# Value stage: who makes the low parts of weights and value blocks, and how far ahead the gate products are made

## What was changed

GpSimd no longer splits value blocks (st_lo) in the value stage. It makes wt_lo of every block instead, and goes on gathering rows. VectorE makes st_lo of every value block, where it made one in four, and no wt_lo. VectorE makes the product w_f two blocks ahead of the row that it adds, where it was one, and ScalarE rounds it two ahead as well. w_f may be overwritten once wt_lo of two blocks before is made; for that the count of wt_l begins at 2.

```diff
@@ -439,6 +439,7 @@
         step = Steps(pool, pool_step)
         pool.sem_inc(st_l[1], 1)
         pool.sem_inc(wc_lo, PRIME)
+        pool.sem_inc(wt_l, PRIME)
         pool.sem_inc(ln_tail, 1)
         n_a, n_b, n_c = 9, 7, 4
         n_mix = 2
@@ -657,30 +658,31 @@
                     pool.sem_inc(waited, 1)
                 gather_rows(v_row[:, k], idx_v[:, half, k:k + 1], v_rows_all, s_vrow[k])
 
-            def rest_value(i, o):
-
-                if o % 4 != 0:
-                    rest_block(4 * i + (QB + EB) // 2 + (o + 2) // 2, o % 2)
+            def share(b, s):
+
+                pool.wait_ge(wt_h, EB * l + b + 1)
+                nc.gpsimd.tensor_tensor(wt_lo[:, s], w_f[:, s], wt_hi[:, s].bitcast(F32), ALU.subtract).then_inc(wt_l, 1)
 
             pool.wait_ge(g_tok, TN // GRP * (l + 1) + OH_G)
             pool.sem_inc(waited, 1)
             numbers_v(0, 0)
-            for k in range(VRING):
-                gather_v(0, 0, k, first=True)
+            for b in range(VRING):
+                gather_v(0, 0, b, first=True)
+                if b < 2:
+                    share(b, b)
             with pool.Fori(0, EB // 8 - 1) as i:
                 for part in range(2):
                     g = 2 * i + 1 + part
                     numbers_v(g, 1 - part)
                     for k in range(VRING):
-                        rest_value(i, 4 * part + k)
+                        share(8 * i + 4 * part + k + 2, k % 2)
                         gather_v(g, 1 - part, k)
-            last_i = EB // 8 - 1
-            numbers_v(2 * last_i + 1, 1)
+            numbers_v(EB // 4 - 1, 1)
             for k in range(VRING):
-                rest_value(last_i, k)
-                gather_v(2 * last_i + 1, 1, k)
-            rest_value(last_i, VRING)
-            rest_value(last_i, VRING + 1)
+                share(EB - 6 + k, k % 2)
+                gather_v(EB // 4 - 1, 1, k)
+            for b in range(EB - 2, EB):
+                share(b, b % 2)
             norm_tail(1)
 
 
@@ -909,12 +911,12 @@
                 act.wait_ge(st_used, ST_PER * l + QB + EB + b + 1)
                 nc.scalar.copy(wt_hi[:, s], w_f[:, s]).then_inc(wt_h, 1)
 
-            round_gated(0, 0)
+            for b in range(2):
+                round_gated(b, b)
             with act.Fori(0, EB // 2 - 1) as i:
                 for s in range(2):
-                    round_gated(2 * i + s + 1, 1 - s)
+                    round_gated(2 * i + s + 2, s)
                     round_block(i + (QB + EB) // 2 + 1, s)
-            round_gated(EB - 1, 1)
             deviation(1)
 
 
@@ -1318,13 +1320,19 @@
             def gated(b, s):
                 i = (b - s) // 2
                 dve.wait_ge(s_gh[s], (EB // 2 * l + i + 1) * 32)
-                dve.wait_ge(g_ev, TN // GRP * (l + 1) + RING)
+                dve.sem_inc(waited, 1)
+                dve.wait_ge(wt_l, EB * l + b + 1)
                 nc.vector.tensor_tensor(w_f[:, s, 0:T_D], g_in[:, s], h_in[:, s, 0:T_D], ALU.mult)
                 nc.vector.tensor_tensor(
                     w_f[:, s, T_D:TN].rearrange("p (w o t) -> p w o t", w=2, o=1), g_stage[:, :, ds(b, 1), :],
                     h_in[:, s, T_D:TN].rearrange("p (w o t) -> p w o t", w=2, o=1), ALU.mult).then_inc(wt_f, 1)
-                dve.wait_ge(wt_h, EB * l + b + 1)
-                nc.vector.tensor_tensor(wt_lo[:, s], w_f[:, s], wt_hi[:, s].bitcast(F32), ALU.subtract).then_inc(wt_l, 1)
+
+            def rest_value(b, s):
+
+                dve.wait_ge(st_h, ST_PER * l + QB + EB + b + 1)
+                nc.vector.tensor_tensor(st_lo[:, s].rearrange("p c f -> p (c f)"), st_raw[:, s],
+                                        st_hi[:, s].rearrange("p c f -> p (c f)").bitcast(F32),
+                                        ALU.subtract).then_inc(st_l[s], 1)
 
             def add_row(b, r):
 
@@ -1334,19 +1342,23 @@
                 nc.vector.scalar_tensor_tensor(out=acc, in0=v_row[:, r], scalar=w_sp[:, ds(b, 1)], in1=acc,
                                                op0=ALU.mult, op1=ALU.add).then_inc(v_acc, 1)
 
-            def four(b, size):
-
-                for k in range(size):
-                    gated(b + k + 1, (k + 1) % 2)
-                    if k == 0:
-                        rest_block(QB + EB + b + 2)
-                    add_row(b + k, k)
-
-            gated(0, 0)
+            dve.wait_ge(g_ev, TN // GRP * (l + 1) + RING)
+            dve.sem_inc(waited, 1)
+            def two(b, r):
+
+                for k in range(2):
+                    gated(b + k + 2, k)
+                    rest_value(b + k + 2, k)
+                    add_row(b + k, r + k)
+
+            for b in range(2):
+                gated(b, b)
             with dve.Fori(0, EB // 4 - 1) as i:
-                four(4 * i, 4)
-            four(EB - 4, 3)
-            add_row(EB - 1, VRING - 1)
+                two(4 * i, 0)
+                two(4 * i + 2, 2)
+            two(EB - 4, 0)
+            for b in range(EB - 2, EB):
+                add_row(b, b % VRING)
 
             for tb in range(TB + 1):
                 if tb < TB:
@@ -1636,7 +1648,7 @@
             def gather(i, s, final=False):
 
                 pe.wait_ge(st_l[s], ST_PER // 2 * l + (QB + EB) // 2 + i + 1 + 1)
-                pe.wait_ge(wt_l, EB * l + 2 * i + s + 1)
+                pe.wait_ge(wt_l, EB * l + 2 * i + s + 1 + PRIME)
                 v_hi = st_hi[:, s].rearrange("p c f -> p (c f)")
                 v_lo = st_lo[:, s].rearrange("p c f -> p (c f)")
                 for d in range(DB):
```

## What the kernel has to compute

```python
def chunk(xc):
    ...
    gates = jax.nn.softmax(cand_s, axis=-1)
    ue = jnp.take(u, experts, axis=0)
    ve = jnp.take(v, experts, axis=0)
    act = jax.nn.gelu(jnp.einsum('chkd,cd->chk', ue, xc), approximate=False)
    return jnp.einsum('chk,chkd->cd', gates.astype(xc.dtype) * act, ve)
```

## The kernel as it stood

| | before |
|---|---|
| median of 3 runs | 3881.47 us (3877.14 to 3884.13) |
| the profiled execution: time / span | 3890.68 / 3888.9 us |
| busy share of the span: PE, PEld, DVE, ACT, POOL | 87%, 76%, 73%, 36%, 50% |
| value stage, 1600 to 1700 us, busy: DVE, ACT, POOL | 83.46, 30.22, 57.22 us |
| L593, GpSimd st_lo, 1550 to 1850 us | x47, mean 2422 ns |
| L802, ScalarE st_hi, 1550 to 1850 us | x61, mean 1046 ns |
| L910, ScalarE wt_hi, 1550 to 1850 us | x61, mean 513 ns |
| L1323, VectorE, second part of w_f | x61, mean 389 ns |
| L1327, VectorE wt_lo | x61, mean 558 ns |

### Its profile

One profiled execution on the slowest core, in us unless ns is written; L12 is line 12 of the kernel. 1 busy time (PEld: TensorE's weight loads), 2 busy tenths in 40 slices (PEclk: granted clock), 3 DMA queues, 4 the chain that ended last, 5 costly groups with the idle time before them and its releaser, 6 DMA issues. The chain is left out here.

```text
span 3888.9 us, 66686 instructions
## 1 busy us (share of the span) xinstructions
PE 3374.8 (87%) x18454; PEld 2943.5 (76%) x18454; DVE 2852.5 (73%) x5617; ACT 1401.9 (36%) x2142; POOL 1956.6 (50%) x1466
## 2 busy tenths in 40 slices
PE   8998986888969888888799989778888798888886
PEld 8877876788969766666598778777788796666664
DVE  1554177899889888888825541878998997888888
ACT  2453342434434333333224533434444343333332
POOL 3434136777613455555444331377775224555554
PEclk9999998999989999999999999889999899999998
DMA  3001236889639687788720012379895486877785
GB/s 147 20 1 60 76 122 234 298 305 313 206 92 229 232 281 279 279 280 281 248 85 12 1 60 82 115 263 307 305 312 170 119 223 238 281 280 280 280 280 192
DMA packets 402479, 765.04 MB, mean 197 GB/s; under 512 B 162400, under 2 KB 261472, under 8 KB 398432
## 3 DMA queue, kind: packets, MB, share of 16 engines
q1 hardware_dynamic: 197088, 462.06, 36.1%
q0 software_dynamic: 73728, 268.47, 18.4%
q10 hardware_dynamic: 131584, 33.56, 4.1%
HBM read 677.98 MB, written 85.98 MB: 196 GB/s over the span
## 5 line engine op out<-in xcount | busy, mean ns | idle before, releaser
L593 POOL TENSOR_TENSOR st_lo<-st_raw,st_hi 128x1024 fp32r<-128x1024 f32 x462 | 1112.8, 2409 | 986.7 <-ACT st_hi L802 983.1
L1384 PE MATMUL ps<-t_hi,st_hi 128*128 128x384 f32 (+1 forms) x2304 | 823.0, 357 | 196.2 <-POOL st_lo L593 189.3
L1386 PE MATMUL ps<-t_hi,st_lo 128*128 128x384 f32 (+1 forms) x2304 | 802.9, 348 | 0.0
L1385 PE MATMUL ps<-t_lo,st_hi 128*128 128x384 f32 (+1 forms) x2304 | 802.8, 348 | 0.0
L802 ACT CAST st_hi<-st_raw 128x1024 fp32r<-128x1024 f32 x544 | 569.5, 1047 | 222.4 <-DMA st_raw<-in_peer_u 129.6
L1384 PEld LDWEIGHTS ps<-t_hi,st_hi 128*128 128x128 f32 x2304 | 441.3, 192 | 250.2 <-POOL st_lo L593 145.3
L1646 PE MATMUL ps<-st_hi,wt_hi 128*128 128x512 f32 x1536 | 505.8, 411 | 137.7 <-DVE wt_lo L1327 127.4
L1646 PEld LDWEIGHTS ps<-st_hi,wt_hi 128*128 128x128 f32 x1536 | 269.9, 188 | 286.6 <-DVE wt_lo L1327 229.0
L1646 PE MATMUL ps<-st_lo,wt_hi 128*128 128x512 f32 x1536 | 478.1, 392 | 0.0
L1646 PE MATMUL ps<-st_hi,wt_lo 128*128 128x512 f32 x1536 | 476.1, 391 | 0.0
L1385 PEld LDWEIGHTS ps<-t_lo,st_hi 128*128 128x128 f32 x2304 | 441.4, 192 | 10.4
(11 more groups left out here) (187 smaller groups left out, 5294.1 us busy)
## 6 DMA issues: line engine op xcount, KB each, us to landing
st_raw<-in_peer_u SPq DMA_DIRECT2D x256, 512.0 KB
st_raw<-in_peer_v SPq DMA_DIRECT2D x256, 512.0 KB
gelu_d<-h_out SPq DMA_DIRECT2D x256, 192.0 KB
h_in<-gelu_d SPq DMA_DIRECT2D x256, 192.0 KB
gates_d<-g_stage ACTq DMA_DIRECT2D x32, 1024.0 KB, 9.9
g_in<-gates_d SPq DMA_DIRECT2D x256, 128.0 KB
w_raw<-in_w_in SPq DMA_DIRECT2D x16, 1168.0 KB, 5.3
st_raw<-in_peer_w_q SPq DMA_DIRECT2D x32, 512.0 KB
```

Source lines behind the costliest of these rows:

```text
L593: nc.gpsimd.tensor_tensor(st_lo[:, s].rearrange("p c f -> p (c f)"), st_raw[:, s], st_hi[:, s].rearrange("p c f -> p (c f)").bitcast(F32), ...
L1384: nc.tensor.matmul(dst, lhs[0], rhs[0], start=first, stop=False)
L1385: nc.tensor.matmul(dst, lhs[0], rhs[1], start=False, stop=False)
L1386: return nc.tensor.matmul(dst, lhs[1], rhs[0], start=False, stop=last)
```

## Measured

Change in run time: +1.0%.

| | before | after |
|---|---|---|
| median | 3881.04 us (3877.14 to 3884.13, 4 runs) | 3920.72 us (3912.75 to 3925.18, 4 runs) |
| ratio to before | | 1.0101, 95% interval 1.0082 to 1.0119 |
| span of the profiled execution | 3888.9 us | 3918.6 us |

What follows compares the result with a forecast made beforehand. TensorE or the DMA was to bound the value stage: 4.36 us a block from TensorE's busy share, taken as 4.43 with the DMA nearly at its limit. Saving 0.43 x 256 = 110 us gave 3771 us, range 3700 to 3850.

Steps and rivals of the forecast that it cites:

- what held the kernel before: Value stage: VectorE's product waits for GpSimd's 2.40 us st_lo, taking 2.63 us instead of 0.42; ScalarE, wt_lo and TensorE wait behind.
- the floor: Value stage after the change: TensorE or the DMA limits, 4.36 us a block from busy share, taken as 4.43 us.
- TensorE's busy share: Value stage: TensorE is busy 4.36 of 4.86 us a block; matmuls back to back would give a little less.
- The DMA term: Value stage loads: 1.38 MB a block, 315 GB/s at 4.36 us, nearly the limit; another stage shows 312 at share 0.92.
- VectorE's work: Value stage, per block: products 0.42 + about 0.3, st_lo 1.23, row 1.28; 3.2 us, 3.5 with gaps, under TensorE's 4.36.
- the chain after a block's end: Value stage: ScalarE needs 0.5 + 1.05 us and VectorE 1.23 us, 2.9 us in all, fitting under one block.
- GpSimd's wt_lo was costed at 0.9 us: Value stage: GpSimd gets 384 columns instead of 1024, by proportion 0.9 us.
- the way to the other side: Value stage: g_in and h_in load behind st_raw; loop closes at 4.95 us a block, about 3905 us; chance of slower 0.08.
- the chance of 0.87: Whole kernel: the chance given to the change making it faster, beside same 0.05 and slower 0.08.

## Looking back

### Why the prediction was wrong

The main cause: VectorE and ScalarE stand in a closed ring, once per block. VectorE's list is product of block b+2, st_lo of b+2, row of b; ScalarE's is wt_hi, then st_hi. The product is made, ScalarE rounds it and only then rounds the value block, VectorE waits 1.64 us for that, makes st_lo, adds the row, and comes to the next product. With the loads issued first, so that none holds it up, one round takes 4.57 us without a collision with GpSimd, and 5.12 us when GpSimd's wt_lo holds up st_lo, as it does in about two blocks of three in the changed kernel. With some waits for loads the mean over the stage was 5.04 us a block, against 4.92 us before, and the kernel went from 3881.04 to 3920.72 us. With only ScalarE's two roundings swapped, the value block first, the ring is open, and so is the load loop told of below; a block takes 4.13 us in steady state and the kernel 3700.61 us, ratio 0.9532 to before.

- Fits the trace, but no run tests it alone: what held the kernel before. The product took up to 2.6 us when GpSimd's 2.4 us subtraction of st_lo ran beside it, and 0.42 us alone; with that subtraction gone from GpSimd it takes 0.419 us in the mean of 59. By the Trainium skill ("SBUF — State Buffer", Who interferes with whom) a VectorE instruction with two SBUF inputs and a GpSimd instruction that reads SBUF share a read interface, and the one that comes second is blocked until the first is done. The traces agree: the product that came second ended 0.28 us after GpSimd did, a little less than the 0.42 us that it takes alone.
- Too high, on the careful side: the floor. A block was forecast at 4.36 us from TensorE's busy share and 4.43 us in the sum. With the ring opened it was 4.13 us, so the forecast of 3771 us was even too slow for a kernel without the ring. The busy share counts more than the matmuls' pace: two start every 0.46 us, the last two before a hole are recorded as 0.61 us long, and the first two after it take 0.55 us to the next. The DMA term was too low as well: 315 GB/s was taken as nearly the limit, and 333 GB/s ran, at DMA share 0.97.
- Wrong, and this step sank the prediction: VectorE's work, 3.2 us a block and 3.5 with gaps, was held against TensorE's 4.36 us, and the chain after a block's end, 0.5 + 1.05 + 1.23 us, was held against one block as well, each by itself. (That chain is 2.8 us; the prediction wrote 2.9.) Both fit alone. But the chain stands inside VectorE's list: while ScalarE makes its 1.56 us of roundings VectorE cannot go on to the row, which it could do at once, and so its period is its work plus the wait. By the prediction's own terms that is 3.2 + 1.55 = 4.8 us, already over the 4.43 us that it took. Measured: 3.2 us + 0.4 us collision + 1.64 us, less 0.2 us of overlaps, 5.05. With the row moved into the wait, VectorE waited 0.4 us for st_hi instead of 1.64.
- Not foreseen: the collision moved. GpSimd's wt_lo was costed at 0.9 us; alone it takes 1.02. In most blocks it begins about 0.4 us ahead of st_lo, because both follow ScalarE's two roundings, and st_lo then takes about 1.7 us instead of 1.23, 1.61 in the mean. With wt_lo cut to a third, st_lo was back at 1.23 us and the kernel took 3883.24 us, level with before (ratio 0.9998). So the ring and the load loop close below it left no gain, and the collision inside the ring made a loss of it.
- Half right: the way to the other side. It named g_in and h_in loaded behind st_raw, a loop of about 6 us of load and 3.9 us of work over two blocks, 4.95 us each and 3905 us. That loop exists: with the row moved alone it closed at 9.66 us (5.9 us to the landed load, 3.75 us of work), 4.83 us a block, and the kernel took 3896.98 us. But in the changed kernel VectorE waited for h_in only 2.7 us in 59 blocks, and with these loads issued first it still took 3902.29 us. It was the second limit, and that 3905 us lies near the measured 3920.72 us is chance. With both removed, the row moved and the loads first, 3699.39 us. The range from 3700 to 3850 us and the chance of 0.87 gave both too little weight, since one closed ring was seen and the other was not looked for.

How many microseconds each of ring, collision and loads has is not settled to the end, since they lie close over each other (5.12 us a round with the collision, 4.83 the load loop, 4.57 the ring without the collision) and removing one shows the next. No run took away the collision and the load loop together; 4.57 us a block, 0.35 less than before, would give about 3790 us (an estimate). That the ring comes first in the changed kernel is shown: it stands, with its wait of 1.64 us, when the loads or the collision are taken away, and the time then falls by 18 or 37 us only. Where ring and load loop are both open it falls by 220 us, once by ScalarE's order and once by VectorE's and SyncE's.

### What to carry to other kernels

When work moves between engines, don't only compare each engine's sum with the bottleneck: walk along each engine's list once around, with the waits for the others in it, and see whether it closes on itself; a wait in the middle of a fixed list is added to the period of everything in it, and so is a collision there. Between an instruction and the one that needs another engine's answer to it, put work that is ready (here the row), and in the other engine's list put what depends on nobody ahead of what waits. After one ring is found, look for the next longest: here opening VectorE's ring alone gave 0.6% over the changed kernel, and it took the second loop, too, to get 5.6%.

### What the runs showed of the hardware

- GpSimd's subtraction collides with VectorE's in both directions. VectorE second: st_lo 1.72 us instead of 1.22 beside a wt_lo that had begun 0.40 us before. VectorE first, 0.10 us ahead: st_lo keeps its 1.22 us and wt_lo takes 1.97 instead of 1.02 us, and then TensorE waits for wt_lo. The timeline of the kernel after:

```profile
1667.09 1.22 DVE L1333 TENSOR_TENSOR st_lo<-st_raw,st_hi 128x1024 fp32r<-128x1024 f32 x1 [1.66 <-ACT st_hi L804]
1667.19 1.97 POOL L664 TENSOR_TENSOR wt_lo<-w_f,wt_hi 128x384 fp32r<-128x384 f32 x1 [0.32 <-POOL idx_v L650]
...
1669.22 0.73 PE L1658 MATMUL ps<-st_hi,wt_hi 128*128 128x512 f32 x2 [1.01 <-POOL wt_lo L664]
```

- GpSimd's row gather waits for VectorE's subtraction too. With the row moved ahead of st_lo, each of 82 gathers (1400 to 1800 us) began while st_lo ran and ended 0.83 to 0.86 us after it; such a gather took 1.65 us in the mean, and 0.96 us with VectorE idle (in the kernel after). A timeline of that run:

```profile
1650.87 1.22 DVE L1333 TENSOR_TENSOR st_lo<-st_raw,st_hi 128x1024 fp32r<-128x1024 f32 x1 [0.46 <-ACT st_hi L804]
1651.22 1.71 POOL L606 DMA_INDIRECT v_row<-in_peer_v,idx_v  x1 [0.23 <-issue]
```

- GpSimd pays for the shape: 128x384 takes 1.02 us alone and 128x1024 2.40 us, so about 0.0022 us a column and 0.19 us on top (an estimate from these two; it gives 0.47 us for 128x128, and the median there was 0.469). VectorE's row instruction, with one input in SBUF and one in PSUM, kept its 1.28 us in every run (1.27 to 1.29, 1550 to 1850 us).
- The DMA share is not a measure of bytes alone: the kernel before moved 283 GB/s at share 0.81, the kernel after 275 GB/s at 0.86. With the ring open it moved 333 GB/s at 0.98. The Trainium skill ("SBUF — State Buffer", Summary: rules for kernel authors) gives about 358 GB/s for transfers between HBM and SBUF; no run here came above 337 GB/s over a stretch of 100 us.
- TensorE's clock was at the level of 2.4 GHz (granted 1.00) in every window of the value stage shown here, with TensorE busy 86% or 99%.
